# Attention masks of a decoder layer: added in the VectorE maximum instead of by TensorE products

## The diff under test

For the prompt steps of groups 0 and 1 and for all sample steps the mask is no longer laid into PSUM by a product with the identity. The scores are written straight to PSUM, and VectorE's `tensor_tensor_reduce` reads them and the bf16 mask, writes the masked scores back into the same PSUM place and gives the row maximum. In a prompt step this takes one instruction for each of the four heads, where one `tensor_reduce` gave all four maxima; in a sample step one instruction replaces one. The prompt steps of group 2 keep the mask product and the `tensor_reduce`.

```diff
--- before.py
+++ after.py
@@ -445,6 +445,7 @@
         return [("gu", j, j, expert) for j in range(4)] + [("down", j, 4 + j, expert) for j in range(2)]
 
 
+    offs = (BS0, BS1, BS2)
     NGU = 6 * (NWIN - GATES0)
     GU0 = len(units) - NGU
     S_SAMPLE = NG * NTILE + 2
@@ -928,8 +929,8 @@
             else:
                 pe.wait_ge(s("qk_T"), 2 * NG * TILES)
             sc = ps[:, 6:8, 0:2 * nb * P].rearrange("p b (h k) -> p b h k", k=nb * P)
-            mask = cbf[:, BPAIR:BPAIR + P] if g == 2 else cbf[:, BPO + (2 - nb) * P:BPO + 2 * P]
-            for b in range(2):
+            mask = cbf[:, BPAIR:BPAIR + P]
+            for b in range(2 if g == 2 else 0):
                 mm(ps[:, 6 + b, 0:2 * nb * P].rearrange("p (h k) -> p h k", k=nb * P), identb,
                    mask.unsqueeze(1).to_broadcast([P, 2, nb * P]), start=True, stop=True)
             for i in range(2):
@@ -945,7 +946,7 @@
                         else:
                             out = sc[:, b, i, part * P:part * P + P]
                             qa, ka = qcols(q, g, j, 0), qcols(k, g, j, part - nb + 1)
-                        last = mm(out, qa, ka, start=False, stop=True, skip_group_check=True)
+                        last = mm(out, qa, ka, start=(g < 2 and i == 0 and part == 0), stop=True, skip_group_check=True)
             last.then_inc(s("attn_s"), 1)
 
         def p_transposes(n):
@@ -975,7 +976,6 @@
             last.then_inc(s("attn_pv"), 1)
 
         NU = NG * NTILE
-        offs = (BS0, BS1, BS2)
 
         def k_transposes(n):
             g, b = divmod(n, NB)
@@ -1001,13 +1001,10 @@
             parts = [(0, nk, ps[:, 6, 0:nk])]
             parts.append((nk, NS, ps[:, 6 + (nk // 512), nk % 512:nk % 512 + NS]))
             for i, (k0, w, out) in enumerate(parts):
-                mm(out, identb, cbf[:, offs[g] + k0:offs[g] + k0 + w], start=(i == 0 or nk == 512), stop=True,
-                   skip_group_check=True)
-            for i, (k0, w, out) in enumerate(parts):
                 for hp in range(2):
                     q = qpad[:, NB * (2 * g + hp) + b, :, :].rearrange("p a b -> p (a b)")
                     rhs = KTs[n % 2][:, hp, 0:nk] if i == 0 else kTs[:, 2 * g + hp, NS * b:NS * b + NS]
-                    last = mm(out[64 * hp:64 * hp + 64, :], q, rhs, start=False, stop=True,
+                    last = mm(out[64 * hp:64 * hp + 64, :], q, rhs, start=(i == 0 or nk == 512), stop=True,
                               skip_group_check=True)
             last.then_inc(s("sattn_s"), 1)
 
@@ -1700,8 +1697,15 @@
             dve.wait_ge(s("attn_s"), n + 1)
             if n:
                 dve.wait_ge(s("nm_ready"), n)
-            own.then_wait(v.tensor_reduce(stat[:, 0, :].rearrange("p (b i) -> p b i", i=2),
-                                          ps[:, 6:8, 0:2 * nk].rearrange("p b (i k) -> p b i k", k=nk), AX.X, ALU.max))
+            if n // NTILE == 2:
+                own.done(v.tensor_reduce(stat[:, 0, :].rearrange("p (b i) -> p b i", i=2),
+                                         ps[:, 6:8, 0:2 * nk].rearrange("p b (i k) -> p b i k", k=nk), AX.X, ALU.max))
+            else:
+                for sl in range(NH):
+                    sc = ps[:, 6 + sl // 2, nk * (sl % 2):nk * (sl % 2) + nk]
+                    own.done(v.tensor_tensor_reduce(sc, sc, cbf[:, BPO + 2 * P - nk:BPO + 2 * P], 1.0, -3.0e38, ALU.add, ALU.max,
+                                                    stat[:, 0, sl:sl + 1]))
+            dve.wait_ge(s("dve_own"), own.n)
             if n >= 4:
                 dve.wait_ge(s(f"attn_st{n % 4}"), 16 * attn_n[n - 4][n % 4])
             own.done(tsc(ob[n % 4][:, :, HD + 1].rearrange("p (i b) -> p b i", b=2),
@@ -1736,7 +1740,8 @@
             dve.wait_ge(s("sattn_s"), n + 1)
             if n:
                 dve.wait_ge(s("snm_ready"), n)
-            own.then_wait(v.tensor_reduce(mx1, flat(6)[:, 0:nk + NS], AX.X, ALU.max))
+            sc = flat(6)[:, 0:nk + NS]
+            own.then_wait(v.tensor_tensor_reduce(sc, sc, cbf[:, offs[g]:offs[g] + nk + NS], 1.0, -3.0e38, ALU.add, ALU.max, mx1))
             if n >= 2:
                 dve.wait_ge(s("sattn_exp"), n - 1)
             tsc(snm[:, n % 2:n % 2 + 1], mx1, -SCALE, None, ALU.mult).then_inc(s("snm_ready"), 1)
```

## What the kernel has to compute

```python
DILATED_GROUPS = ((128, 1), (512, 4), (2048, 16))

def dilated_attn_prompt(q, k, v, window, dil):
    ...
    sc = jnp.einsum('bnqrhd,bnkrhd->bnrhqk', qb, kb).astype(jnp.float32) * SCALE
    ...
    valid = ((dist >= 0) & (dist <= blk))[None] & (key_sub >= 0)
    sc = jnp.where(valid[None, :, None, None], sc, NEG_INF)
    lse = jax.nn.logsumexp(sc, axis=-1)
    p = jnp.exp(sc - lse[..., None]).astype(v.dtype)
    o = jnp.einsum('bnrhqk,bnkrhd->bnqrhd', p, vb)
    ...

def dilated_attn_sample(q, k_all, v_all, window, dil):
    ...
    sc = jnp.einsum('bthd,btnhd->bthn', q, kg).astype(jnp.float32) * SCALE
    sc = jnp.where(valid[None, :, None, :], sc, NEG_INF)
    lse = jax.nn.logsumexp(sc, axis=-1)
    ...
```

## Where the time went without the edit

| | before |
|---|---|
| time, median of 3 runs (lowest to highest) | 1786.44 us (1785.76 to 1787.35) |
| profiled execution: time / span | 1786.94 us / 1784.9 us |
| TensorE matmul busy, of the span | 1675.9 us (94%) |
| VectorE busy | 1011.5 us (57%) |
| ScalarE busy | 775.2 us (43%) |
| 560 to 600 us (prompt steps): TensorE / VectorE / ScalarE busy | 40.00 / 13.94 / 11.31 us |
| 760 to 800 us (sample steps): TensorE / VectorE / ScalarE busy | 40.00 / 10.89 / 13.08 us |
| granted TensorE clock in both of these stretches | 1.00 of full speed |

### Its profile

The page is one execution under the profiler, slowest core; times in us unless marked ns, Lnnn a source line. Parts: engine busy times, 40 slices in busy tenths (PEclk is TensorE's granted clock), DMA queues, the critical chain, the costliest instruction groups (busy, mean ns, idle before and its releaser), DMA issues.

```text
span 1784.9 us, 27983 instructions
## 1 busy us (share of the span) xinstructions
PE 1675.9 (94%) x11032; PEld 1511.6 (85%) x11032; DVE 1011.5 (57%) x1427; ACT 775.2 (43%) x1038; POOL 311.2 (17%) x346
## 2 busy tenths in 40 slices
PE   6999999999999999999999899699999999999980
PEld 5999988899988999989999788578888888888860
DVE  5113411167763333223564433589999899898965
ACT  6222211133333233233311122277777778787850
POOL 0000300000010112211011400013233333232310
PEclk9999999999999999999999999699999999999995
DMA  6322523212132223465843312689999999999958
GB/s 191 122 75 87 177 77 124 81 56 95 56 138 102 91 88 96 125 203 174 291 143 115 110 71 71 241 289 378 376 382 374 374 377 401 390 391 380 389 194 300
DMA packets 123930, 365.69 MB, mean 205 GB/s; under 512 B 20129, under 2 KB 80097, under 8 KB 97618
## 3 DMA queue, kind: packets, MB, share of 16 engines
q1 hardware_dynamic: 103250, 312.77, 48.3%
q0 software_dynamic: 19344, 46.99, 7.2%
q10 hardware_dynamic: 1232, 4.46, 0.6%
HBM read 330.41 MB, written 68.52 MB: 224 GB/s over the span
## 4 chain that ended last, share of the span: by engine, by line
PE 89%; DVE 5%; DMA 3%; ACT 1%; issue 1%; POOL 0%; SPq 0%; DVEq 0%; POOLq 0%; ACTq 0%
PE ps L801 15%; PE ps L803 15%; PE ps L802 15%; PE ps L1197 6%; PE ps L1199 6%; PE ps L1198 6%; PE ps L1220 3%; PE ps L1222 3%; PE ps L1221 3%; PE ps L973 2%; PE ps L948 2%; PE ps L1186 2%; DVE part L2024 1%; DMA out_y_prompt<-part 1%; PE ps L874 1%; PE ps L957 1%
## 5 line engine op out<-in xcount | busy, mean ns | idle before, releaser
L801 PE MATMUL ps<-part,part 128*128 128x256 f32 (+3 forms) x1912 | 608.9, 318 | 12.3 <-DVE part L1817 8.5
L803 PE MATMUL ps<-part,part 128*128 128x256 f32 (+3 forms) x1912 | 594.3, 311 | 0.0
L802 PE MATMUL ps<-part,part 128*128 128x256 f32 (+3 forms) x1912 | 594.1, 311 | 0.0
L2024 DVE TENSOR_TENSOR part<-part,part 128x2048 fp32r<-128x2048 f32 x192 | 438.8, 2292 | 58.5 <-ACT part L1490 54.2
L1490 ACT ACTIVATE part<-part 128x2048 fp32r<-128x2048 f32 x192 | 368.2, 1919 | 122.5 <-PE ps L1199 88.6
L801 PEld LDWEIGHTS ps<-part,part 128*128 128x128 f32 x1912 | 366.5, 192 | 21.4 <-DVE part L1817 10.4
L802 PEld LDWEIGHTS ps<-part,part 128*128 128x128 f32 x1912 | 366.9, 192 | 4.6
L803 PEld LDWEIGHTS ps<-part,part 128*128 128x128 f32 x1912 | 366.1, 191 | 5.2
L1197 PE MATMUL ps<-part,part 128*128 128x512 f32 x512 | 204.6, 400 | 5.1 <-DVE part L2030 4.0
L1199 PE MATMUL ps<-part,part 128*128 128x512 f32 x512 | 201.1, 393 | 0.0
L1198 PE MATMUL ps<-part,part 128*128 128x512 f32 x512 | 200.9, 392 | 0.0
(11 more groups left out here) (238 smaller groups left out, 1930.5 us busy)
## 6 DMA issues: line engine op xcount, KB each, us to landing
part<-w_gate SPq DMA_DIRECT2D x64, 1024.0 KB, 7.8
part<-w_up SPq DMA_DIRECT2D x64, 1024.0 KB, 7.2
part<-w_down SPq DMA_DIRECT2D x64, 1024.0 KB, 7.1
part<-w_in SPq DMA_DIRECT2D x25, 1024.0 KB, 5.5
part<-x_prompt SPq DMA_DIRECT2D x16, 512.0 KB, 3.6
part<-expert_out_scratch SPq DMA_DIRECT2D x8, 1024.0 KB, 6.8
gate_scratch<-part POOLq DMA_DIRECT2D x32, 192.0 KB, 3.1
part<-gate_scratch SPq DMA_DIRECT2D x4, 1088.0 KB, 7.5
```

The lines of the kernel that those rows point to most:

```text
L801: mm(out, lhs[0](k), rhs[0](k), start=(k == 0), stop=False)
L802: mm(out, lhs[0](k), rhs[1](k), start=False, stop=False)
L803: last = mm(out, lhs[1](k), rhs[0](k), start=False, stop=(k == n - 1))
L2024: tt(elo[:, off % NSPL, :], eraw[:, off % NRAW, :], ehi[:, off % NSPL, :].bitcast(F32), ALU.subtract)\
```

## Measured

Run time went down by 0.57%.

The changed kernel takes 1776.61 us (median of 5 runs, 1773.81 to 1778.03) against 1786.12 us for the kernel before in the same comparison. The ratio is 0.9943 with a 95% interval of 0.993 to 0.9957, so it is faster by 7.7 to 12.5 us.

What follows compares the result with a forecast made beforehand. TensorE was taken to bound the kernel where the change acts: 5.9 and 1.3 us from prompt steps and 2.4 us from sample steps make about 9.6 us, less about 0.7 us given back, so 1777.5 us, between 1774.0 and 1782.5.

Steps and rivals of the forecast that it cites:

- TensorE bounds the attention, so its time counts in full: Both attention stretches: TensorE busy throughout at full granted clock, so the about 9.6 us it loses is all on the path.
- A prompt step with two blocks was to save 0.54 us: Prompt steps: masks hold TensorE about 0.54 us in two-block steps, eleven giving 5.9 us; five one-block steps give 1.3 us.
- The prompt steps were to gain 6.5 us, with 0.7 us given back at the first step: Prompt attention: 5.9 us and 1.3 us saved, about 0.7 us given back where no gate work hides VectorE.
- The sample steps were to gain 2.4 us: Sample attention: their mask line holds 0.8% of the 305 us chain, 2.4 us, with one VectorE instruction replacing one.
- VectorE's longer work was to be hidden: Prompt steps: four instructions take 1.7 to 2 us against 1.23, within 2.7 us of slack, except the first step.
- The slower case: In-place PSUM instruction at a third of SBUF rate: slack overrun some 0.6 us a step, about 1792 us; slower's chance 0.06.
- Later stages were to start earlier by the same amount: Stages after the attention: they start earlier by the same amount that the attention gains.

## Looking back

### Why the prediction was right, and which terms were off

The main cause of the outcome is that the mask products, which laid the masks into PSUM ahead of the scores, held TensorE where it is busy almost without a break, and that nothing took their place there. With the prompt steps alone changed the kernel took 1781.42 us against 1786.27 us, with the sample steps alone 1782.96 us; together that is 4.9 + 3.3 = 8.2 us of the 9.5 us by which the medians of the whole change and the kernel before differ (interval 7.7 to 12.5 us). With VectorE's new work kept and the mask products put back as well, the gain was gone (1786.88 us); with VectorE as before and the mask products issued twice the kernel took 1794.18 us, 7.9 us more than the kernel before.

- **TensorE bounds the attention, so its time counts in full.** Right. In the stretches of prompt and sample steps TensorE is busy for 40.00 of 40.00 us before and after, at a granted clock of 1.00. Its one wait in the attention before is 4.1 us, in the second prompt step. In a prompt step with two blocks of 128 keys for each head, the pair of mask products issued a second time cost 0.43 us, and taken away it gave 0.44 us, both read from the scores of one step to those of the next.
- **A prompt step with two blocks was to save 0.54 us, read from the start of the mask products to the start of the scores, and one with one block about half.** This term was too large. A step with two blocks became 7.86 - 7.42 = 0.44 us shorter, one with one block 0.23 to 0.24 us. Some of the 0.54 us is a hand-over to the scores that stays: without masks the scores start 0.24 us behind the last projection product, where projection products follow each other at 0.15 us. The 0.43 us of a second pair is the price of the products without the hand-over.
- **The prompt steps were to gain 6.5 us, with 0.7 us given back at the first step.** They gained 5.5 us in the trace (192.8 to 187.3 us), to which eleven steps at 0.44 and five at 0.23 us less the loss come. The loss was 0.4 us and not 0.7: TensorE's wait for the first exponentials grew from 4.1 to 4.5 us.
- **The sample steps were to gain 2.4 us, by the share of their mask line in the chain.** With only the sample steps changed they gained 3.2 us in the trace. The term was too small because the chain was read to 840 us only, while the mask products of the samples run on to 870.4 us:

```profile
L1004 PE MATMUL ps<-cbf x48: 169/194/380, 725.5 to 870.4; 128*128 128x8 bf16 x24, 128*128 128x128 bf16 x8, 128*128 128x512 bf16 x8, 128*128 128x256 bf16 x8
```

In the chain from 840 to 885 us this line has another 1.6%, 0.7 us, and 2.4 + 0.7 us is near the 3.2 us. In the whole change the sample steps gained 2.3 us, so the number came out near by luck: at the last sample step a new wait of 0.7 us appeared, as a transfer landed late and VectorE was then busy for 3.36 us with another operand's split ahead of the maximum. That a gap could open in the sample steps was not foreseen.
- **VectorE's longer work was to be hidden.** Right, apart from the first step, as forecast. With the mask products put back and VectorE's new work kept, only the second prompt step's scores came later than before, by 0.46 us. Four instructions of 256 columns took 1.63 us instead of 1.23 in a prompt step, a little under the forecast 1.7 to 2 us; 2.7 us had passed between the end of the exponentials and the next write to their PSUM banks. The slower case, an in-place instruction at a third of the rate, did not come: 520 columns took 707 ns and 264 columns 439 ns, and the reductions that they replaced 700 and 431 ns. The rows after, then before:

```profile
L1744 DVE CUSTOM_DVE_ANT_0 ps<-ps,cbf 128x520 f32<-128x520 f32 x8 | 5.7, 707 | 35.7 <-PE ps L1007 35.7
L1744 DVE CUSTOM_DVE_ANT_0 ps<-ps,cbf 128x264 f32<-128x264 f32 x8 | 3.5, 439 | 16.1 <-PE ps L1007 16.1
```

```profile
L1739 DVE TENSOR_REDUCE stat<-ps 128x1 f32<-128x520 f32 x8 | 5.6, 700 | 37.6 <-PE ps L1010 37.6
L1739 DVE TENSOR_REDUCE stat<-ps 128x1 f32<-128x264 f32 x8 | 3.4, 431 | 20.0 <-PE ps L1010 20.0
```

Both come to 1.05 ns for a further column (268 and 269 ns for 256 columns). The Trainium skill, page VectorE: DVE Perf Modes, section Why PSUM operands drop a tier, says that fp32 operands in PSUM allow only the plain rate of one result a cycle; the trace agrees, as the reduction and the new instruction run alike there, at the rate of the fp32 `tensor_tensor` in SBUF (1224 ns for 1024 columns and 2292 ns for 2048 before, 1.04 ns for a further column).
- **Later stages were to start earlier by the same amount.** Right within the spread of the runs: with only the prompt steps changed these took 5.5 us less and the kernel 4.9, with only the sample steps changed these took 3.2 us less and the kernel 3.3. For the whole change the stages that it touches gained in the trace 5.5 + 2.3 = 7.8 us, and the profiled spans differ by 12.0 us. The other 4.2 us lie ahead of the attention (1.7 us), in the merge (1.8 us) and behind (0.7 us). Nothing shows them to be the change's: over the traces of six kernels the stage ahead of the attention took 526.4 to 529.3 us and the merge 144.6 to 146.7 us, with the shortest merge in the kernel that issues the masks twice. What of the 9.5 us between the medians goes beyond the 8.2 us of the two parts is inside the interval and stays unexplained.

The predicted 1777.5 us was a gain of 8.9 us, put together from a prompt term 1.0 us too large and a sample term that was 0.8 us too small and came near by the new wait. So the mechanism was right, and part of the closeness to the measured 9.5 us is luck: the stages that the change touches account for 7.8 us of it in the trace.

### What to carry to other kernels

Where TensorE is busy without a break, as here, a small product ahead of larger ones costs its columns in full (0.43 us for two products of 512), and moving it to an engine with slack is worth that and no more; read the price from the step-to-step distance and not from start to start, since the hand-over to the next kind of product stays (0.44 against 0.54 us here), and over the whole stage, since a window that ends early leaves steps out. Before moving work, measure the slack from the last reader of the buffer to the next writer, and look for the steps that have less of it: the first one, and those where the receiving engine has a long instruction of its own in the way. A control that adds the new work without taking the old away shows in one run whether the new work is hidden.

### What was not expected of the hardware

One instruction and the read of its maximum cost little more than the reduction alone: in a sample step of 264 columns VectorE's next instruction starts 0.53 us behind the start of the pair, and 0.47 us behind the start of the reduction before. Four pairs of 256 columns took 1.63 us, with 0.34 to 0.39 us from one start to the next, although the rows of the two list 0.43 to 0.47 and 0.14 us; the rows overlap. The read itself took 81 to 89 ns in an existing use of the instruction and 141 ns here in the median.
